# The h split of the last ordinary pair moved into the first pair of sevens, and the four input sums moved from GpSimd to VectorE

### What is the reference?

```python
def swiglu(h, w_gate, w_up, w_down):
    return (jax.nn.silu(h @ w_gate) * (h @ w_up)) @ w_down
...
    xp = xp + swiglu(rmsnorm(xp, norm_ffn[i]), ffn_w_gate[i], ffn_w_up[i], ffn_w_down[i])
    xs = xs + swiglu(rmsnorm(xs, norm_ffn[i]), ffn_w_gate[i], ffn_w_up[i], ffn_w_down[i])
```

### What does the change do?

The sums of the normalised input run on VectorE in the second ordinary pair, between the gate's and the up's eviction, and no longer on GpSimd. On ScalarE and VectorE the h split of the last ordinary pair leaves that pair and runs inside the first pair of sevens, at its third block (b = 2). VectorE forms the h of the last ordinary pair ahead of the weight sums of the second pair of sevens (`w_sum_2(1)`). The first copy of the first pair of sevens waits for ScalarE's own Silu of that pair.

```diff
--- before.py
+++ after.py
@@ -1478,8 +1478,9 @@
                         for b in (5, 6):
                             x_high(b)
                             high(0, b)
-                    h_high(c)
-                    for b in ((), (0,), (1, 2, 3), ())[c]:
+                    if c + 1 < PLAIN:
+                        h_high(c)
+                    for b in ((1, 2, 3) if c + 2 == PLAIN else (0,) if c + 3 == PLAIN else ()):
                         x_high(b)
 
                 def join(j, ahead, last):
@@ -1496,8 +1497,10 @@
                         if b in (0, 2, 4):
                             if J:
                                 act.wait_ge(joined, 4 * J - 3 + b // 2)
+                            if j == 0 and b == 0:
+                                act.wait_ge(sg_ready, FT * layer + PLAIN)
                             act.activation(begun[b // 2][:], pair[:, J % 2, 0:HALF], ACT.Copy).then_inc(begun_ok, 1)
-                        if b == 0 and j not in (0, PAIRS_OF[1][0]):
+                        if b == (0 if j else 2) and j != PAIRS_OF[1][0]:
                             h_high(f - 1)
                         ahead(b)
                     if last:
@@ -2012,6 +2015,14 @@
                     if c == 0:
                         for k in range(4):
                             scaled(k)
+                    if c == 1:
+                        dve.wait_ge(x_scaled, layer + 1)
+                        dve.wait_ge(stored, 16 * STORED[("pool0", "conv", "attn", "pool1")[layer]])
+                        for to, a, b, made in ((xt[:, 0], xn1[:, 0:4], xn0[:, 0:4], 0), (xt[:, 1], xn1[:, 4:8], xt[:, 0], 1),
+                                         (xt3[:], xn0[:, 4:8], xt[:, 1], 2), (xt[:, 2], xn1[:, 4:8], xn1[:, 0:4], 0)):
+                            if made:
+                                dve.wait_ge(x_summed, 4 * layer + made)
+                            dve.tensor_tensor(to, a, b, ALU.subtract).then_inc(x_summed, 1)
                     dve.wait_ge(units_done, n.start + 2)
                     dve.tensor_tensor(halves(up2[:]), accumulator(At(1)), halves(rstd[:]), ALU.mult).then_inc(evacuated, 1)
                     if c + 1 == PLAIN:
@@ -2020,18 +2031,19 @@
                         for b in (5, 6):
                             x_low(b)
                             low(0, b)
-                        w_sum_2(1)
                     dve.wait_ge(sg_ready, f + 1)
                     dve.wait_ge(evacuated, m0 + 2 * c + 2)
                     dve.tensor_tensor(h2[:], up2[:], silu2[:], ALU.mult).then_inc(h_ready, 1)
                     if c + 1 < PLAIN:
                         split(n + 3)
-                    h_low(c)
+                        h_low(c)
+                    else:
+                        w_sum_2(1)
                     if c == 0:
                         for k in range(4, KT):
                             last = scaled(k)
                         last.then_inc(x_scaled, 1)
-                    for b in ((), (0,), (1, 2, 3), ())[c]:
+                    for b in ((1, 2, 3) if c + 2 == PLAIN else (0,) if c + 3 == PLAIN else ()):
                         x_low(b)
 
                 def join(j, ahead, last):
@@ -2494,23 +2506,12 @@
             pool_e.dma_start(vec_rows[122:123, 2, :], attn_subln).then_inc(vecs_in[1], 16)
             for j, src in enumerate((attn_lq1, attn_lk1, attn_lq2, attn_lk2)):
                 pool_e.dma_start(lam_rows[:, j, :], src[0].partition_broadcast(P)).then_inc(lam_in, 16)
-            def ffn(layer):
-
-                pool_e.wait_ge(x_scaled, layer + 1)
-                pool_e.wait_ge(stored, 16 * STORED[("pool0", "conv", "attn", "pool1")[layer]])
-                for to, a, b, made in ((xt[:, 0], xn1[:, 0:4], xn0[:, 0:4], 0), (xt[:, 1], xn1[:, 4:8], xt[:, 0], 1),
-                                 (xt3[:], xn0[:, 4:8], xt[:, 1], 2), (xt[:, 2], xn1[:, 4:8], xn1[:, 0:4], 0)):
-                    if made:
-                        pool_e.wait_ge(x_summed, 4 * layer + made)
-                    pool_e.tensor_tensor(to, a, b, ALU.subtract).then_inc(x_summed, 1)
-
             for q in range(2):
                 if q:
                     state_rows(1)
                 add_squares(6 * q + 1)
                 if q == 0:
                     state_rows(0)
-                ffn(3 * q)
                 if q:
                     break
                 add_squares(2)
@@ -2542,7 +2543,6 @@
                     pool_e.tensor_tensor(glu[:, k, 0:T], glu[:, k - 1, 0:T], glu[:, k, 0:T], ALU.add).then_inc(csq_added, 1)
                 store_stage(TP["conv"] + 6, HIST_C, conv_state_p[0, 0], conv_state_s[0, :, HIST_C - 1, :])
                 add_squares(3)
-                ffn(1)
                 add_squares(4)
 
                 k_out = k_rows_p[0, 0].rearrange("(b p) h c d -> p b h (c d)", p=P)
@@ -2595,7 +2595,6 @@
                     pool_e.dma_start(k_rows_s[0, b, 0].rearrange("h c d -> h (c d)"), ks_rows_sb[rows_b, :]).then_inc(stored, 16)
                     pool_e.dma_start(v_rows_s[0, b, 0], vs_rows_sb[rows_b, :]).then_inc(stored, 16)
                 add_squares(5)
-                ffn(2)
                 add_squares(6)
             for m in range(KT - 1):
                 tb = TP["end"] + 2 * m
```

### What does the profiler show before the change?

The page is one execution under the profiler, slowest core; times in us unless marked ns, Lnnn a source line. Parts: engine busy times, 40 slices in busy tenths (PEclk is TensorE's granted clock), DMA queues, the critical chain, the costliest instruction groups (busy, mean ns, idle before and its releaser), DMA issues.

```text
span 2086.5 us, 41712 instructions
## 1 busy us (share of the span) xinstructions
PE 2011.4 (96%) x16672; PEld 1943.3 (93%) x16672; DVE 1427.9 (68%) x2394; ACT 1062.6 (51%) x1842; POOL 301.7 (14%) x269
## 2 busy tenths in 40 slices
PE   8999999999899999999999979989999998999999
PEld 7999999997499999999999859989999998999999
DVE  4985697468768846974566655885597369847962
ACT  5553365365455534653777744553365354624642
POOL 3300000169322000001111123200000122000001
PEclk9999999999999999999999999999999999999999
DMA  5233333244222323333532343233343322333432
GB/s 184 73 99 87 108 102 97 76 132 111 70 71 71 102 84 109 102 97 88 180 117 76 123 161 84 81 82 98 96 114 93 114 56 82 90 90 107 110 93 81
DMA packets 350021, 208.22 MB, mean 100 GB/s; under 512 B 9897, under 2 KB 340553, under 8 KB 349812
## 3 DMA queue, kind: packets, MB, share of 16 engines
q1 hardware_dynamic: 345988, 198.26, 32.8%
q0 software_dynamic: 3472, 6.96, 1.0%
q10 hardware_dynamic: 384, 0.55, 0.1%
HBM read 194.53 MB, written 8.60 MB: 97 GB/s over the span
## 4 chain that ended last, share of the span: by engine, by line
PE 83%; DVE 7%; POOL 4%; issue 3%; ACT 2%; DMA 1%; SPq 0%; POOLq 0%; DVEq 0%; ACTq 0%
PE acc L671 41%; PE pair L871 20%; PE acc L871 10%; PE bank L871 5%; POOL conv L2539 4%; DVE w_lo L1814 1%; PE pair L1080 1%; PE pair L752 1%; PE bank L1100 1%; DVE xn L1955 1%; DMA hist_rows<-in_state_pool 1%; PE pair L1055 1%; DVE pair L2155 1%; DVE xt_lo L1964 1%; PE acc L1124 0%
## 5 line engine op out<-in xcount | busy, mean ns | idle before, releaser
L1312 ACT ACTIVATE w_hi<-raw 128x768 fp32r<-128x768 f32 (+1 forms) x220 | 199.4, 906 | 435.6 <-PE acc L671 432.5
L1814 DVE TENSOR_TENSOR w_lo<-raw,w_hi 128x768 fp32r<-128x768 f32 (+1 forms) x220 | 258.2, 1174 | 215.5 <-ACT w_hi L1312 210.0
L671 PE MATMUL acc<-h_hi,w_hi 128*128 128x260 f32 x1408 | 399.0, 283 | 0.0
L671 PE MATMUL acc<-h_lo,w_hi 128*128 128x260 f32 x1408 | 398.3, 283 | 0.0
L671 PE MATMUL acc<-h_hi,w_lo 128*128 128x260 f32 x1408 | 397.7, 282 | 0.0
L671 PE MATMUL acc<-xin_hi,w_hi 128*128 128x260 f32 x1152 | 332.0, 288 | 6.9 <-DVE w_lo L1814 5.7
L671 PE MATMUL acc<-xin_hi,w_lo 128*128 128x260 f32 x1152 | 325.5, 283 | 0.0
L671 PE MATMUL acc<-xin_lo,w_hi 128*128 128x260 f32 x1152 | 324.9, 282 | 0.0
L671 PEld LDWEIGHTS acc<-h_hi,w_hi 128*128 128x128 f32 x1408 | 265.3, 188 | 0.3
L671 PEld LDWEIGHTS acc<-h_hi,w_lo 128*128 128x128 f32 x1408 | 265.1, 188 | 0.0
L671 PEld LDWEIGHTS acc<-h_lo,w_hi 128*128 128x128 f32 x1408 | 264.8, 188 | 0.0
(11 more groups left out here) (445 smaller groups left out, 5341.8 us busy)
## 6 DMA issues: line engine op xcount, KB each, us to landing
raw<-in_ffn_w_gate SPq DMA_DIRECT2D x88, 512.0 KB, 3.9
raw<-in_ffn_w_up SPq DMA_DIRECT2D x88, 512.0 KB, 5.2
raw<-in_ffn_w_down SPq DMA_DIRECT2D x64, 384.0 KB, 3.5
raw<-in_ffn_w_down SPq DMA_DIRECT2D x64, 320.0 KB, 3.3
raw<-in_attn_w_qkv SPq DMA_DIRECT2D x24, 512.0 KB, 3.9
raw<-in_conv_w_in SPq DMA_DIRECT2D x16, 512.0 KB, 4.1
raw<-in_conv_w_out SPq DMA_DIRECT2D x8, 512.0 KB, 4.3
in_mix<-in_cache_k SPq DMA_DIRECT2D x8, 512.0 KB, 5.2
```

Of the source, the lines that this page charges most:

```text
L671: last = pe.matmul(acc[:, b, 0:HALF], w[:, w_tile * P:(w_tile + 1) * P], v[:, h * HALF:(h + 1) * HALF], start=start and t == 0, stop=stop ...
L1312: act.activation(w_hi[n.slot(2)][:, 0:cols], raw[:, q.slot(4), 0:cols], ACT.Copy).then_inc(split_hi, 1)
L1814: dve.tensor_tensor(w_lo[n.slot(2)][:, 0:cols], raw[:, raw_of(n).slot(4), 0:cols], w_hi[n.slot(2)][:, 0:cols].bitcast(F32), ALU.subtract). ...
```

### What were the times without the change?

| | before |
|---|---|
| median of three runs | 2087.13 us (2086.98 to 2091.86) |
| profiled execution, its own time | 2088.29 us |
| span of the profile | 2086.5 us |
| TensorE (PE) busy | 2011.4 us, 96% |
| VectorE (DVE) busy | 1427.9 us, 68% |
| ScalarE (ACT) busy | 1062.6 us, 51% |
| GpSimd (POOL) busy | 301.7 us, 14% |

### What did the forecast say?

Each layer's gain was bounded by 3.3 us (VectorE) and 5.9 us (TensorE); 5 us was taken, 20 us in all, with the sums neutral for TensorE, giving 2067 us, 8 in 10 between 2058 and 2077.

### Faster or slower?

The edit saved 1.1% of the run time.

| | before | after |
|---|---|---|
| median, four runs each | 2087.06 us (2084.48 to 2091.86) | 2064.04 us (2058.03 to 2070.39) |
| ratio, 95% interval | | 0.9891 (0.9857 to 0.9925) |
| span of the profile | 2086.5 us | 2058.8 us |
| TensorE busy | 2011.4 us, 96% | 1999.7 us, 97% |
| mean granted TensorE clock | 0.984 | 0.995 |

What follows compares the result with a forecast made beforehand.

Steps and rivals of the forecast that it cites:

- 5 us a layer: Passage from ordinary pairs to sevens: gain taken between 3.3 us by VectorE and 5.9 by TensorE, 20 us in all.
- TensorE's wait for the first copy: At the passage to sevens, TensorE's wait on ScalarE's first copy shrinks from 7.2 to about 1.6 us.
- The slow matmuls behind that long wait: Third layer, matmuls 0.22 us apart instead of 0.12 until 1368.74: 4.06 us for 19 steps, about 1.8 us excess.
- A second wait of about 1.8 us: ScalarE's third copy stands behind a Silu waiting for VectorE: about 1.8 us more waiting for TensorE.
- the lower of two bounds: VectorE, if it waits no more, has the first seven's h near 1373, only 3.3 us earlier.
- The upper bound, 5.9 us by TensorE: TensorE's gain per layer at the passage: 5.6 and 1.8 of pace, less 1.8, and 0.3 of rounding.
- The four input sums: On VectorE about 1.24 us each, 5 us a layer; about 6.3 us of stretch returns; TensorE neither gains nor loses.
- The way to a slower end: Sums ahead of an accumulator's eviction and next weights' split hold TensorE about 6 us a layer: 2098 us; slower 0.04.

### Why the prediction came out right, with several terms mis-sized

The main cause, by the runs: before, ScalarE's split of the last ordinary h stood in its program ahead of the first copy that TensorE needs, and waited 5.09 us for VectorE. With the split moved behind the first two copies, TensorE's waits for copies fell from 28.9 us in four waits to 13.7 us in twelve, and the granted clock around them rose to 1.00, from between 0.94 and 0.96. With that move alone (and VectorE's h ahead of the next weight sums, which goes with it) the four FFNs were 21.0 us shorter, and the kernel ran at 0.9918 of the time before (0.9891 to 0.9945). With the four sums alone on VectorE they were 1.9 us shorter, and the ratio was 0.9988 (0.9973 to 1.0002). The whole change gained 22.6 us there and ran at 0.9891 (0.9857 to 0.9925).

The forecast was a gain of 20 us, to 2067 us; the medians gave 23.0 us and 2064.04. The mechanism, the split ahead of the first copy, was right. That the number came so near is in part luck: 5 us a layer was picked between two figures, what VectorE would allow and what TensorE would gain, and neither came true. Point by point:

- TensorE's wait for the first copy was to shrink from 7.2 to about 1.6 us. It is 1.51 us in the third layer. It ends when ScalarE is through with its weight splits, as said.
- The slow matmuls behind that long wait were counted as given back, about 1.8 us a layer. The step was right and the term a little small. The rows of the third layer, read as 19 steps in 4.06 us, hold 18 steps up to 1368.74. From the first matmul behind the wait to the second block of the next pair lie six blocks of twelve matmuls, 8.64 us at 0.12 us each; before they took 10.37, 10.93, 10.63 and 11.16 us, 8.5 us too many in all, 2.1 a layer. After, the granted clock is 1.00 in the windows around all four passages, where it was 0.94 to 0.96. This is over a third of the gain.
- A second wait of about 1.8 us was foreseen at the third copy, behind a Silu that waits for VectorE. It is 1.55 us. A third one, 0.39 us in the next pair of sevens, was not foreseen; together they are 1.94 us. But the Silu is not the cause in the sense that moving the copy would help: with the third copy made ahead of that Silu, the wait reappeared in the next pair of sevens (1.29 + 0.62 us for 0.39), and TensorE went on at 59.43 us behind the first gate as against 59.44.
- VectorE was to have the first seven's h only 3.3 us earlier, the sum of its former waits, and this was taken as what VectorE allows of a layer's gain, the lower of two bounds. The term was too small: that h was ready 61.54 us behind the first gate before (1376.48 less 1314.94) and 57.39 after (1357.86 less 1300.47), 4.15 us earlier. Back to back, VectorE starts a 0.69 us operation every 0.60 us, and an operation that has to wait loses this overlap as well: of the 4.15 us, 3.4 are idle time, 0.6 are overlap, and 0.1 shorter operations. Nor did it limit the layer: the third one gained 5.16 us. Before, TensorE had no wait for a copy after its 7.2 us one, so it did not depend on how late that h was, and it could gain more than the h did.
- The upper bound, 5.9 us by TensorE, had 0.3 us "of rounding" in it that no row shows. The runs show a loss in its place: each wait costs more than its idle time, as the sum below has it. The fourth layer went past this bound even so.
- So 5 us a layer was a little low: the four layers gained 5.61, 5.44, 5.16 and 6.40 us.
- The four input sums on VectorE were to be neither gain nor loss to TensorE. That step was read from the third layer and missed in two others. Their cost was as forecast, 1.24 us each for 1.24, and in the second and third layers moving them alone changed the start of the first copy by 0.01 us or less. In the first and fourth layers it made that start 0.74 and 0.76 us earlier, because there TensorE had waited for weight splits stretched by GpSimd: with the sums on GpSimd its waits for weight splits were 6.0 us in eight waits over the whole kernel, without them 5.2 in six. That is 1.5 us of the 22.6, with what two restarts fewer save.
- The way to a slower end, the sums holding up an accumulator or the next weights, did not come: in the third layer VectorE ended the second pair's work early enough to wait 3.36 us for the third pair's up, where it had waited 0.80 before.

The terms add up to 15.2 us of waits, 8.5 of slow matmuls and 1.5 of weight splits, less 2.5 for restarts. Of these, 1.3 are for eight more waits (a wait with 1.55 us idle costs 1.83 from start to start where the pace is 0.12, so 0.16 beside the idle time), and 1.2 because the step behind each of the twelve takes 0.22 us in place of 0.12. That is 22.7 us, where the last copies show 22.6 and the medians 23.0. The difference of the two profiles' spans, 27.7 us, is not the measure of the change: 2.9 us of it lie ahead of the first FFN and 2.2 between the last copy of one FFN and the first gate of the next; the change edits neither stretch.

### What carries over to other kernels?

An operation that waits for a late engine, placed in an in-order program ahead of a short one that the busiest engine needs, can cost that engine the whole wait (here 5.7 of 7.2 us in each layer); put the short one first and check that nothing it overwrites is still read. Then look at who sets the new end: reordering the next engine in the row gained nothing (0.04 us at most) where it only hands on the lateness of a third. Work shortened on an engine counted only from the last point at which that engine waits for the critical one: of 2.3 us taken from VectorE's stretch ahead of the passage, 0.7 arrived.

### What did the runs show of the hardware?

VectorE and GpSimd stretch each other, but not in every operation. In the first layer of the kernel before, while GpSimd formed the sums:

```profile
74.22 6.17 POOL L2505 TENSOR_TENSOR xt<-xn,xt 128x1040 f32<-128x1040 f32 x2
75.15 0.69 DVE L2016 TENSOR_TENSOR up<-acc,rstd 128x520 f32<-128x520 f32 x1
...
75.94 2.16 DVE L2026 TENSOR_TENSOR h<-up,silu 128x520 f32<-128x520 f32 x1
78.02 3.45 DVE L1814 TENSOR_TENSOR w_lo<-raw,w_hi 128x1024 fp32r<-128x1024 f32 x1
```

The up, with one input in PSUM (`acc`), took its usual 0.69 us; h and the weight split, with both inputs in SBUF, took 2.16 and 3.45 us against 0.70 and 1.22 alone. The sums took VectorE 1.23 to 1.24 us. On GpSimd the first, begun beside an eviction from PSUM, took 2.46 us, and the other three, begun while VectorE had an operation with both inputs in SBUF under way, 2.77 to 3.42 us, the same in all four layers within 0.02. The Trainium skill, page "SBUF — State Buffer", section "Who interferes with whom", says that a VectorE instruction with two SBUF inputs contends with a GpSimd instruction that reads SBUF, and that one with at most one such input, outside certain fast modes, does not; the trace agrees, by the numbers above.

TensorE's clock fell to the lower of its two levels, 1.2 in place of 2.4 GHz, behind each of the four 7.2 us waits: matmuls 0.22 us apart in place of 0.12. In the changed kernel it stayed at 1.00 behind waits of 1.5 us in all four layers. With the two input splits moved earlier it fell in the third layer behind a wait of 1.77 us, matmuls 0.22 us apart from 1349.05 to 1352.30, and not behind those of 1.77 to 1.80 us in the three other layers. There the 24 matmuls from that wait to the second block of the next pair took 4.51 us, in the second layer 2.97. That is where the third layer of that run lost its gain of 0.7 us: a wait of this length was cheap in three layers of four.

The start of the program is not the same from run to run. In the six profiles the first FFN's first gate was evicted between 54.2 and 60.5 us, where the code ahead of it is the same, with a granted clock of 1.00 and 0.87 over the first 54 us at the two ends. A difference of a few us between single runs of such kernels says nothing; marks inside the layers do.
